# The low parts of layer 0's weights moved from GpSimd to VectorE

**Profiler page.** One profiled execution on the slowest core, in us unless ns is written; L12 is line 12 of the kernel. 1 busy time (PEld: TensorE's weight loads), 2 busy tenths in 40 slices (PEclk: granted clock), 3 DMA queues, 4 the chain that ended last, 5 costly groups with the idle time before them and its releaser, 6 DMA issues.

```text
span 1534.1 us, 19100 instructions; the slowest of 8 cores (1526.1 to 1534.1 us)
## 1 busy us (share of the span) xinstructions
PE 1478.2 (96%) x7755; PEld 1271.5 (83%) x7755; DVE 878.3 (57%) x1112; ACT 514.2 (34%) x817; POOL 500.7 (33%) x277
## 2 busy tenths in 40 slices
PE   5899999999999999999999999999998999998998
PEld 4688888888788888888888888888778899898898
DVE  6874335575752534435252443526757777768887
ACT  4211111321430312112121212122346688855554
POOL 0032223122122222222212121212218645635886
PEclk8999999999999999999999999999999999999999
DMA  9442232143031231313132231313212100016775
GB/s 290 157 124 109 83 110 83 69 139 122 14 124 69 83 110 56 123 41 124 42 104 88 83 110 56 123 42 101 63 55 63 49 16 29 29 45 217 244 241 164
DMA packets 45418, 153.09 MB, mean 100 GB/s; under 512 B 5522, under 2 KB 8084, under 8 KB 45332
## 3 DMA queue, kind: packets, MB, share of 16 engines
q1 hardware_dynamic: 45332, 151.88, 29.8%
HBM read 151.10 MB, written 0.75 MB: 99 GB/s over the span
## 4 chain that ended last, share of the span: by engine, by line
PE 81%; DVE 10%; ACT 3%; issue 3%; DMA 2%; POOL 1%; SPq 1%; DVEq 0%; ACTq 0%; POOLq 0%
PE ps L1069 68%; PE ps L1347 3%; DVE up_sq L1976 3%; PE ps L1277 3%; PE ps L1076 2%; PE ps L1366 1%; DVE w_hl L486 1%; DMA shift_rows<-in_mod_rows_dram 1%; PE ps L1325 1%; DMA w_raw<-in_wall_dram 1%; PE ps L1077 1%; PE ps L1300 1%; ACT w_hl L717 1%; POOL w_hl L486 1%; DVE up_sum L1971 1%
## 5 line engine op out<-in xcount | busy, mean ns | idle before, releaser
L1069 PE MATMUL ps<-h,w_hl 128*128 128x512 f32 x3168 | 732.9, 393 | 14.8 <-DVE h L1583 5.0
L1069 PEld LDWEIGHTS ps<-h,w_hl 128*128 128x128 f32 x3168 | 597.2, 189 | 144.3 <-DVE h L1522 9.0
L486 POOL TENSOR_TENSOR w_hl<-w_raw,w_hl 128x1024 fp32r<-128x1024 f32 (+3 forms) x149 | 375.1, 2522 | 952.5 <-ACT w_hl L717 952.3
L1069 PE MATMUL ps<-hid,w_hl 128*128 128x512 f32 x1536 | 350.1, 390 | 0.0
L1069 PEld LDWEIGHTS ps<-hid,w_hl 128*128 128x128 f32 x1536 | 288.3, 188 | 59.6
L717 ACT ACTIVATE w_hl<-w_raw 128x1024 fp32r<-128x1024 f32 (+3 forms) x188 | 189.8, 1019 | 432.8 <-PE ps L1069 310.3
L1474 DVE CUSTOM_DVE_ANT_0 mod_raw<-mod_raw,cond_row 128x1024 f32<-128x1024 f32 x80 | 176.9, 2212 | 67.9 <-ACT tmp L784 66.3
L1545 DVE SCALAR_TENSOR_TENSOR x<-ps,mod,x 128x1024 f32<-128x1024 f32 (+1 forms) x77 | 93.5, 1214 | 186.8 <-PE ps L1069 186.0
L1687 DVE SCALAR_TENSOR_TENSOR tmp<-ps,tmp 128x1024 f32<-128x1024 f32 x32 | 39.2, 1225 | 165.5 <-ACT tmp L824 165.5
L824 ACT ACTIVATE tmp<-ps 128x1024 f32<-128x1024 f32 x32 | 32.9, 1028 | 210.2 <-PE ps L1069 210.2
L1076 PE MATMUL ps<-h_own,w_hl 128*128 128x296 f32 x256 | 66.1, 348 | 6.8 <-POOL w_hl L486 3.9
(11 more groups left out here) (189 smaller groups left out, 1506.2 us busy)
## 6 DMA issues: line engine op xcount, KB each, us to landing
w_raw<-in_wall_dram SPq DMA_DIRECT2D x172, 512.0 KB, 4.6
mod_raw<-in_mod_rows_dram SPq DMA_DIRECT2D x80, 512.0 KB, 4.6
x<-in_x_t_dram SPq DMA_DIRECT2D x8, 512.0 KB, 10.5
scale_rows<-in_mod_rows_dram SPq DMA_DIRECT2D x8, 512.0 KB, 19.4
shift_rows<-in_mod_rows_dram SPq DMA_DIRECT2D x8, 512.0 KB, 19.2
w_raw<-in_wall_dram SPq DMA_DIRECT2D x8, 256.0 KB, 2.6
w_raw<-in_wall_dram SPq DMA_DIRECT2D x4, 384.0 KB, 4.9
mod_raw<-in_wall_dram SPq DMA_DIRECT2D x2, 512.0 KB, 19.6
```

The source lines that it names most:

```text
L486: eng.tensor_tensor(hl_of(b)[:, 1, 0:words], raw_of(b)[0][:, 0:words], hl_of(b)[:, 0, 0:words].bitcast(F32), ALU.subtract).then_inc(w_lo_d ...
L1069: ins = pe.matmul(out[:, half(z)], w[:, a, cols], src[:, b, k, half(z)], start=first and n == 0, stop=last and n == 2)
```

**Timings so far.**

| what | before |
|---|---|
| median of 3 runs | 1540.7 us (1540.05 to 1647.62) |
| profiled execution, its own time | 1535.93 us |
| its span on the slowest core | 1534.1 us |
| TensorE busy | 1478.2 us (96%) |
| VectorE busy | 878.3 us (57%) |
| ScalarE busy | 514.2 us (34%) |
| GpSimd busy | 500.7 us (33%) |
| low parts on GpSimd (L486) | 149, 375.1 us in sum |
| low parts on VectorE (L486) | 39 of the main group, 61.2 us in sum |

**Computes.**

```python
for i in range(DEPTH):                                   # DEPTH = 2
    sh1, sc1, g1, sh2, sc2, g2 = split(silu(cond) @ mod_w[i] + mod_b[i], 6)
    h = rmsnorm(x, norm1_g[i]) * (1 + sc1) + sh1
    if i == 0:                                           # gated short convolution
        bg, cg, xv = split(h @ w_in, 3)                  # 1024 -> 3 * 1024
        y = (bg * dwconv3(cg * xv, conv_w, conv_b)) @ w_out
    else:                                                # multi-head latent attention
        y = mla_latent(h, ...)                           # w_dkv, w_dq, w_uq, w_ukv, w_o
    x = x + g1 * y
    h = rmsnorm(x, norm2_g[i]) * (1 + sc2) + sh2
    x = x + g2 * (square(relu(h @ mlp_w1[i])) @ mlp_w2[i])   # 1024 -> 4096 -> 1024
```

**Patch.** Layer 0's low parts from block 4 up to the latents are no longer made by GpSimd. The same subtraction is placed among VectorE's instructions, at fixed places in its order. The diff, cut in its later part:

```diff
 def lo_engine(b):
     odd_late = b >= B_WO + RINGS[1][2] and (b - B_WO) % 2
-    return "vector" if b < FIRST_INS or B_DQ < b < B_UQ or odd_late else "pool"
+    return "vector" if b < B_UQ or odd_late else "pool"
...
             ahead = RINGS[0][2]
-            for b in range(FIRST_INS, B_LAT + ahead):
-                split_lo(pool, b)
             freed(pool, ("down", CHUNKS - 1, KT - 1))
             pool.tensor_copy(x_own[:, :, :], x[:, :, 0:OWN]).then_inc(own_copied, 1)
...
+            ahead = RINGS[0][2]
             for f in range(KT):
                 freed(dve, ("in", 3 * f))
                 mod_next()
+                if f:
+                    split_lo(dve, 3 * f - 1 + ahead)
                 name = ("in", 3 * f + 1)
                 got = full(dve, name)
                 dve.tensor_tensor(z[:, 1:N + 1], got, tmp[0][:, :], ALU.mult).then_inc(free_of(name), 1)
                 if f < KT - 1:
                     mod_next()
+                if f:
+                    split_lo(dve, 3 * f + ahead)
                 freed(dve, name)
                 if f == 0:
                     full(dve, ("in", FIRST_INS - 1))
...
                 else:
                     mod_next()
+                split_lo(dve, 3 * f + 1 + ahead)
                 name = ("in", 3 * f + 2)
                 got = full(dve, name)
                 dve.tensor_tensor(v32[:, f, :], got, u[:, :], ALU.mult).then_inc(free_of(name), 1)
...
                 residual(("out", j), gate)
                 add_square()
+                split_lo(dve, B_OUT + j + ahead)
...
             residual(first, gate, 1)
+            split_lo(dve, B_OUT + whole + ahead)
             add_square(half(1))
...
                     mod_next()
+                    split_lo(dve, B_MLP0 + ahead + c * BLOCKS_CHUNK + t)
...
+                    if j in ((2, 4) if last else range(1, KT, 2)):
+                        split_lo(dve, B_MLP0 + ahead + c * BLOCKS_CHUNK + HT + (j - 1) // 2)
...
             add_square(half(0))
             add_square(half(0))
+            split_lo(dve, B_LAT + 1)
             residual(first, gate, 1)
```

More of the change, by code:

```diff
@@ L1651, in _ @@
             low_of_conv(KT - 1)
+            split_lo(dve, BLOCKS_IN - 1 + ahead)
             mod_next()
@@ L1675, in _ @@
             residual(first, gate, 1)
+            split_lo(dve, B_OUT + whole + ahead)
             add_square(half(1))
             normed(1, ("rstd", 1, 0), half(0), among={1: lambda: residual(second, gate, 1), 2: lambda: add_square(half(1)),
-                                                      4: lambda: half_invert(1, 1)})
+                                                      4: lambda: half_invert(1, 1),
+                                                      6: lambda: split_lo(dve, B_OUT + whole + 1 + ahead)})
             normed(1, ("rstd", 1, 1), half(1))
@@ L1720, in _ @@
             normed(2, ("rstd", 2, 0), half(0), among={0: lambda: residual(third, gate, 1), 1: lambda: add_square(half(1)),
-                                                      4: lambda: half_invert(2, 1)})
+                                                      4: lambda: half_invert(2, 1), 6: lambda: split_lo(dve, B_LAT + 2)})
             normed(2, ("rstd", 2, 1), half(1))
```

**Forecast.** The prediction took TensorE to bound layer 0, busy without a gap from 90 to 350 us. Its sum was 1540.7 + 10 (stand) + 1.5 (clock) - 2 (norms), about 1550 us, range 1544 to 1555.

**Outcome.** The edit cost 0.53% of the run time.

The changed kernel took 1548.7 us (median of 4 runs, 1547.6 to 1549.9), the kernel before 1540.4 us in the same comparison: a ratio of 1.0053, with a 95% interval of 1.0039 to 1.0067. It is slower by about 8.3 us. Executions in which one die ran at a visibly lower clock are left out of every ratio here; of the third experiment only two executions remain for that reason.

A forecast was written before the change was run, and what follows sets the result against it.

The forecast's parts named there:

- main term: Layer 0, ahead of block 4: TensorE stands about 10 us because block 4's low part comes too late.
- About a hundred low parts off the path cost nothing by their own time: Layer 0: TensorE bounds it, so the moved low parts' cost on VectorE, 1.18 us each, is off the path.
- all later low parts meet their time: Layer 0 after block 4: low parts have one to two blocks of TensorE work, about 11 us each, to be made in.
- TensorE stands about 10 us ahead of block 4: Start of block 4: its low part is ready only at 98.2 us, behind VectorE's first convolution and third dot product.
- The estimate behind it: VectorE ahead of block 4's low part: without GpSimd beside it, some operations shorten, about 4.5 us in all.
- the way to no loss: First convolution shortens more, to a stand of 6 us, and norm gaps with their lost clock close: 1540 us; no separate chance.
- 1.5 us for a lower clock at the restart: TensorE's restart at block 4: 1.5 us added for a lower clock after so long a stand.
- 2 us back at the two norms: Two norms: VectorE loses collisions with GpSimd, gains one 1.2 us subtraction each; 2 of 5.3 us of gaps come back.

The follow-up runs named there:

- the third experiment: The changed kernel with 41 additional TensorE products ahead of block 4, their result overwritten; 1547.7 and 1549.4 us, ratio 1.0057 to the kernel before.

**Why the prediction was right in its main term, and where it missed.**

The prediction was slower by about 9.5 us (10 + 1.5 - 2), 1550 us, with the range 1544 to 1555; 1548.7 was measured against 1540.4 before, 8.3 us more. The main cause of the slowdown is that the low part of one weight block, the first that is not worked in the opening group of four (block 4), now stands behind VectorE's first convolution, so that TensorE waits 10.1 us for it and has no slack to make that up. With that low part alone put first in VectorE's loop, and everything else of the change kept, the kernel took 1537.4 us (0.9977 of the kernel before, 0.9966 to 0.9987). With that one low part alone moved and the rest left on GpSimd it took 1553.0 us (1.0085, 1.0067 to 1.0103).

Point by point:

- **About a hundred low parts off the path cost nothing by their own time: nearly right.** VectorE took 95 subtractions of 1.22 us (1.18 was forecast), 116 us in all, with no more busy time (878.3 us before, 878.5 after), and TensorE was busy without a gap at a granted clock of 1.00 in 440 to 1000 us, as before (560.0 of 560 us on core 4). The step said that all later low parts meet their time. One does not: TensorE waits 0.75 us for one more low part, at about 322 us, where the output product begins with two blocks worked together and VectorE makes the second one's low part behind its last convolution (at 320.8 us on core 4). That step failed, by less than a microsecond. With block 4's low part put first, block 5's was late as well, by 1.7 us, which the longer wait had hidden.
- **TensorE stands about 10 us ahead of block 4: right.** The low part was forecast for 98.2 us; on the slowest core it was ready at 99.1, with TensorE's last products ahead of it 0.9 us later too (87.59 against 86.69 us), and the wait was 10.1 us. The estimate behind it held as well. Three stretches of VectorE's work that had taken 2.52, 2.28 and 3.29 us beside GpSimd took 1.22, 1.21 and 1.26 us without it, 4.4 us less in all where 4.5 was said. So the way to no loss that the prediction named, a stand of only 6 us, did not come about.
- **1.5 us for a lower clock at the restart: too small.** The prediction set this figure down without working it out. After the stand the granted clock was 0.50 from 98.6 to 102 us, the lower of the two levels of 1.2 and 2.4 GHz, and 0.87 in the mean of 98 to 118 us. With the stand filled by products that nobody uses, the clock was 1.00 there, and the same 972 products took 220.6 us and not 222.8. The term is 2.2 us on that core, 2.4 us in the median of the cores. The Trainium skill, TensorE: Matmul & The Clock Gate, section What's actually happening, says that the engine's clock is halved when it has been idle and comes back once it is busy; the traces agree, with 0.50 after ten idle microseconds and 1.00 without them.
- **2 us back at the two norms: too small.** They won 2.9 us (19.21 to 16.35, from the first norm's first sum of squares on TensorE to its last spread of reciprocal roots) and 0.8 us (36.46 to 35.66, from the second norm's first sum of squares to the first product of the query's input), 3.7 us in medians of the cores. The mechanism was the one named, VectorE losing its collisions with GpSimd and gaining one subtraction. At the first norm of the kernel before, one row's scaling took 2.86 us beside a GpSimd subtraction, as the timeline of core 4 shows; with none beside it, it takes 0.75:

```profile
398.69 2.47 POOL L486 TENSOR_TENSOR w_hl<-w_raw,w_hl 128x1024 fp32r<-128x1024 f32 x1 [6.68 <-ACT w_hl L717]
398.85 2.86 DVE L1513 SCALAR_TENSOR_TENSOR tmp<-x,gain,tmp 128x512 f32<-128x512 f32 x1
...
402.42 2.51 PE L1069 MATMUL ps<-h,w_hl 128*128 128x512 f32 x6 [0.44 <-DVE h L1522]
```

  I counted the gaps of TensorE there and not what the collision had cost beyond them: behind it, six products took 2.51 us where six at full clock take 1.65. From 350 to 440 us the granted clock is 1.00 after the change, not 0.98. Two of the eight cores (2 and 7) kept a clock of 1.00 at that norm before the change too; the norm took 18.7 us there, and 19.15 to 19.92 on the others, so the clock is the smaller part of the gain. At the second norm the gain is small. By its timeline VectorE's extra subtraction stands in the chain that the next products wait for, and a copy of GpSimd's, begun at 1112.19 us, lengthens a row of VectorE's from 0.75 to 1.66 us. TensorE's first two waits there grew from 1.38 and 0.33 us to 1.72 and 1.24, and a third of 1.58 us went away. No run tests this reading. The timeline of core 4 after:

```profile
1103.66 1.23 DVE L486 TENSOR_TENSOR w_hl<-w_raw,w_hl 128x1024 fp32r<-128x1024 f32 x1 [1.65 <-ACT w_hl L715]
...
1111.52 1.65 PE L1067 MATMUL ps<-h,w_hl 128*128 128x512 f32 x6 [1.72 <-DVE h L1520]
...
1112.19 1.62 POOL L600 COPY x_own<-x 128x1184 f32<-128x1184 f32 x1 [1111.32 <-DVE x L1543]
...
1112.70 1.66 DVE L1520 SCALAR_TENSOR_TENSOR h<-tmp,mod,h 128x512 fp32r<-128x512 f32 x1
...
1114.41 1.66 PE L1067 MATMUL ps<-h,w_hl 128*128 128x512 f32 x6 [1.24 <-DVE h L1520]
```

The three misses nearly cancel: 0.8 us for the one more wait and 0.9 us more for the clock against 1.7 us more from the norms. That the total fell so close to the forecast is in part luck. The terms as measured, 10.1, 2.4, 0.8 and -3.7 us, add up to 9.6 us, and the kernel took 8.3 us more, with a 95% interval of 6.0 to 10.3; what makes the 1.3 us between them stays open. The share of the clock and of the norms in the total was read from stretches of the trace; only the 10 us stand with its restart was also shown by the kernel's time.

**What to carry to other kernels.**

When work moves to an engine that runs in one fixed order, the question is not whether that engine has room (here 57% busy before and after) but where in its order each result stands against the moment when someone waits for it. Look first at the seams, the first turn of a loop and the passage between stages, where the usual lead of one or two blocks is not there: one misplaced instruction of 1.2 us cost a wait of 10.1 us, more than the 3.7 us that the change won at the norms. And a wait can hide a shorter one behind it: when the 10.1 us wait was taken away, the next block waited 1.7 us.

**What the runs showed of the hardware.**

VectorE's operations on two tiles in SBUF are lengthened by GpSimd's subtractions: the dot product of 128x1024 fell from 2212 to 1219 ns in the mean when GpSimd was idle. Which of the two begins first decides. On core 4 of the kernel before, 52 of the 80 dot products began while a subtraction was running; together they took 79.1 us more than as many alone, of 95.2 us in which the two overlapped. Another 14 were running when a subtraction began beside them, and these took 1.22 us, as alone: the one at 100.23 us is such a one, with a subtraction from 101.04 us on. An operation that reads PSUM and a single tile in SBUF is not lengthened: the gating product at 88.78 us of the kernel before took 1.22 us while GpSimd was in the middle of two subtractions (85.37 to 91.12 us), and takes 1.22 us with GpSimd idle.

The Trainium skill, SBUF — State Buffer, section Who interferes with whom, states this: a VectorE instruction with two inputs in SBUF contends with a GpSimd instruction that reads SBUF, one with at most one such input, outside the two-port modes, does not. The rows here agree. What I had not expected is how large it is over a kernel, 79 us of VectorE's time in the dot products alone, and that in layer 0 only the two norms became shorter for TensorE by losing it.
